# Expert turns with whole-row gathers transposed on TensorE, another row order in the gate and up panels, and a TensorE loop in place of unrolled turns

## The diff under test

Five things change together. The gate and up panels are read with `(k p)`: partition p holds row k*128 + p. The next turn's tokens are gathered as 128 whole rows of 4 KB by one indirect DMA, with one row number each. TensorE transposes them in eight 128x128 blocks into banks 6 and 7 and ScalarE copies these to `xg`; the VectorE block transposes are gone. The row-number matmuls become two of 8 columns and two of 72 columns in place of two of 144 columns (each of these is recorded as two). TensorE runs one loop over all turns but the last, with `hint_back_edge=True`.

```diff
@@ in_rows
-                n, width = (4, 512) if c == ECH - 1 else (2, 1024)
-                s_ = w[bass.ds(e, 1), :, c * 1024:c * 1024 + width].rearrange("a (p k) n -> p (a k) n", k=KT)
-                return s_[:, n * i:n * i + n, :]
+                if c == ECH - 1:
+                    s_ = w[bass.ds(e, 1), i * 512:i * 512 + 512, c * 1024:c * 1024 + 512]
+                else:
+                    s_ = w[bass.ds(e, 1), i * 256:i * 256 + 256, c * 1024:(c + 1) * 1024]
+                return s_.rearrange("a (k p) n -> p (a k) n", p=P)
@@ GpSimd, body
-                    for t in range(TILES):
-                        pool.indirect_dma_start(picked[:, t * 256:(t + 1) * 256], None, h2_rows.rearrange("r (q c) -> (r q) c", q=4),
-                                                bass.IndirectOffsetOnAxis(ap=gather_rows[:, t:t + 1].bitcast(U32), axis=0))\
-                            .then_inc(sem("rows_gathered"), 16)
+                    pool.indirect_dma_start(picked[:, :], None, h2_rows, bass.IndirectOffsetOnAxis(ap=gather_rows[:, :].bitcast(U32), axis=0))\
+                        .then_inc(sem("rows_gathered"), 16)
@@ ScalarE, body
+                gathered_sb(it * 2 + 2)
                 silu(used(GN + 8), True)
@@ VectorE, body
                 if not last:
                     dve.wait_ge(sem("numbers_read"), it + 1)
+                    select(it + 1)
                     select32(it + 1).then_inc(sem("sel_ready"), 1)
...
-                    next_turn_rows(it + 1, it + 2).then_inc(sem("numbers_read"), 1)
+                    next_turn_rows(it + 1, it + 2)
+                    dve.tensor_scalar(gather_rows[:, :], bank[6][:, 0:1], -1.0, 0.0, ALU.add, ALU.max).then_inc(sem("numbers_read"), 1)
                 hidden(it * ECH + 3, False, False)
-                if not last:
-                    dve.wait_ge(sem("rows_gathered"), it * 16 * TILES + 16 * TILES + 16)
-                    for t in range(TILES):
-                        i = dve.transpose(xg[:, t, :, :], picked[:, t * 256:(t + 1) * 256].rearrange("p (j k) -> p k j", k=KT))
-                    i.then_inc(sem("xg_ready"), 2)
@@ TensorE
             def row_numbers():
                 for b in range(TB):
-                    i = pe.matmul(bank[6][:, 0:TURNS * 2 * TILES], sel32[:, b, :], tilerow[:, b, :, :].rearrange("p e t -> p (e t)"),
+                    pe.matmul(bank[6][:, 0:NE], sel[:, b, :].bitcast(F32), rowno[:, b, :], start=b == 0, stop=b == TB - 1)
+                for b in range(TB):
+                    i = pe.matmul(bank[6][:, NE:NE + TURNS * TILES], sel32[:, b, :], tilerow[:, b, :, :].rearrange("p e t -> p (e t)"),
                                   start=b == 0, stop=b == TB - 1)
                 i.then_inc(sem("numbers_psum"), 1)
...
+            def gather_T():
                 for h in range(2):
-                    pe.wait_ge(sem("picked_ready"), 2)
                     for k in range(4):
-                        i = pe.transpose(bank[6 + h][:, k * P:(k + 1) * P], by_block[:, 4 * h + k], ident)
+                        d_ = slice((4 * h + k) * P, (4 * h + k + 1) * P)
+                        i = pe.transpose(bank[6 + h][:, k * P:(k + 1) * P], picked[:, d_], ident)
                     i.then_inc(sem("gath_psum"), 1)
...
                 gate_up(B_MOE + G3, it, 0, 4, False)
+                if not last:
+                    pe.wait_ge(sem("ehT_ready"), it * ECH + 3)
+                    pe.wait_ge(sem("rows_gathered"), it * 16 + 32)
+                    gather_T()
                 down(B_MOE + D2, it, it * ECH + 2, True, 0, 4, True, False, False)
...
-            for it in range(NE - 2):
-                body(it, False)
-            with pe.Fori(NE - 2, final) as it:
+            with nc.Fori(0, final, engines=[pe.engine], hint_back_edge=True) as it:
                 body(it, False)
             body(final, True)
```

More of the change, by code:

```diff
@@ L75, in table @@
     parts["iota32"] = j % TILE + 0 * i
-    parts["dump"] = np.where(j < TILES, 4 * (2 * SEQ + TILE * j + i % TILE), 0) + i // TILE
+    parts["dump"] = 4 * (2 * SEQ + TILE * j + i % TILE) + i // TILE
     at, out = 0, []
@@ L168, in trunk @@
     picked = at("picked", D, W0 + 16)
+    rowno = at("rowno", TB * NE, W0 + 30)[:, :].rearrange("p (b e) -> p b e", b=TB)
     rowcol = at("rowcol", 4, W0 + 30.125)
-    next_rows = at("next_rows", 2 * TILES, W0 + 30.25, I32)
-    gather_rows = next_rows[:, TILES:2 * TILES]
+    gather_rows = at("gather_rows", 1, W0 + 30.1875, I32)
+    next_rows = at("next_rows", TILES, W0 + 30.25, I32)
     scatter_rows = at("scatter_rows", TILES, W0 + 30.3125, I32)
     dest = at("dest", TB * TURNS, W0 + 30.5)[:, :].rearrange("p (b e) -> p b e", b=TB)
-    tilerow = at("tilerow", TB * TURNS * 2 * TILES, W0 + 30.75)[:, :].rearrange("p (b e t) -> p b e t", b=TB, t=2 * TILES)
+    tilerow = at("tilerow", TB * TURNS * TILES, W0 + 31)[:, :].rearrange("p (b e t) -> p b e t", b=TB, t=TILES)
     over1, over2, pos32 = (at(n_, TB * (TURNS + 1), W0 + kb)[:, :].rearrange("p (b e) -> p b e", b=TB)
@@ L178, in trunk @@
     y_rows = nc.dram_tensor("y_rows", [2 * SEQ + P, D], F32).ap()
-    xg_rows = at("xg", KT * SLOTS, W0 + 22)
-    xg = xg_rows[:, :].rearrange("p (t k s) -> p t k s", t=TILES, k=KT)
+    xg = at("xg", KT * SLOTS, W0 + 22)[:, :].rearrange("p (k s) -> p k s", k=KT)
     ylast = at("ylast", TILES * 256, W0 + 26)
@@ L190, in trunk @@
     late = at("late", 2 * P, W0 + 70)
-    iota32, dump = late[:, 0:P], late[:, P:P + 2 * TILES]
+    iota32, dump = late[:, 0:P], late[:, P:P + TILES]
     hTf = at("hTf", KT * SEQ, W0 + 34)[:, :].rearrange("p (k t) -> p k t", k=KT)
@@ L853, in picked_rows, with gathered_sb @@
                     act.copy(picked[:, h * 512:(h + 1) * 512], bank[6 + h]).then_inc(sem("picked_ready"), 1)
-            def gathered_sb():
+            def gathered_sb(done):
                 for h in range(2):
[L857 to L860, removed]
+                    act.wait_ge(sem("gath_psum"), done + (h + 1))
+                    act.copy(xg[:, 4 * h:4 * h + 4, :], bank[6 + h].rearrange("p (k s) -> p k s", k=4)[:, :, 0:SLOTS])\
+                        .then_inc(sem("xg_ready"), 1)
             def output_row(used, dst, name):
@@ L885, in _ @@
             picked_rows(0)
-            gathered_sb()
+            gathered_sb(0)
             silu(P_MOE + 8, True)
@@ L1277, in body @@
                     dve.wait_ge(sem("y_stored"), it * 48 + 112)
-                    dve.tensor_copy(scatter_rows[:, :], next_rows[:, 0:TILES]).then_inc(sem("scatter_rows_ready"), 1)
+                    dve.tensor_copy(scatter_rows[:, :], next_rows[:, :]).then_inc(sem("scatter_rows_ready"), 1)
                     dve.wait_ge(sem("scatter_rows_ready"), it + 2)
-                    next_turn_rows(it + 1, it + 2).then_inc(sem("numbers_read"), 1)
+                    next_turn_rows(it + 1, it + 2)
+                    dve.tensor_scalar(gather_rows[:, :], bank[6][:, 0:1], -1.0, 0.0, ALU.add, ALU.max).then_inc(sem("numbers_read"), 1)
                 hidden(it * ECH + 3, False, False)
-                if not last:
-                    dve.wait_ge(sem("rows_gathered"), it * 16 * TILES + 16 * TILES + 16)
-                    for t in range(TILES):
-                        i = dve.transpose(xg[:, t, :, :], picked[:, t * 256:(t + 1) * 256].rearrange("p (j k) -> p k j", k=KT))
-                    i.then_inc(sem("xg_ready"), 2)
                 if last:
@@ L1293, in next_turn_rows @@
                 dve.wait_ge(sem("numbers_psum"), count)
-                e_ = bank[6][:, 0:TURNS * 2 * TILES].rearrange("p (e t) -> p e t", t=2 * TILES)[:, bass.ds(turn, 1), :]
+                e_ = bank[6][:, NE:NE + TURNS * TILES].rearrange("p (e t) -> p e t", t=TILES)[:, bass.ds(turn, 1), :]
                 return dve.scalar_tensor_tensor(out=next_rows[:, :].unsqueeze(1), in0=e_, scalar=4.0, in1=dump.unsqueeze(1),
@@ L1346, in _ @@
             for b in range(TB):
-                i = dve.tensor_scalar(rowcol[:, b:b + 1], rowcol[:, 2:3], -1.0, 128.0 + b * P, ALU.mult, ALU.add)
+                i = dve.tensor_scalar(rowcol[:, b:b + 1], rowcol[:, 2:3], -1.0, 129.0 + b * P, ALU.mult, ALU.add)
             link(i)
             for b in range(TB):
+                dve.tensor_copy(rowno[:, b, :], rowcol[:, b:b + 1].broadcast_to([P, NE]))
                 i = dve.tensor_scalar(dest[:, b, 0:NE], oh2[:, b * NE:(b + 1) * NE], float(SEQ), rowcol[:, b:b + 1], ALU.mult, ALU.add)
@@ L1354, in _ @@
             link(i)
-            link(dve.scalar_tensor_tensor(out=dest, in0=dest, scalar=-2.0 * SEQ, in1=pos[:, :, 0:TURNS],
+            link(dve.scalar_tensor_tensor(out=dest, in0=dest, scalar=-2.0 * SEQ - 1.0, in1=pos[:, :, 0:TURNS],
                                           op0=ALU.add, op1=ALU.subtract))
[L1357 to L1368, removed]
+            dve.tensor_tensor(tilerow[:, :, :, 1], dest, over1[:, :, 0:TURNS], ALU.mult)
+            link(dve.tensor_tensor(tilerow[:, :, :, 2], dest, over2[:, :, 0:TURNS], ALU.mult))
```

(21 more changed lines are left out.)

## What the kernel has to compute

```python
def swiglu(h, w_gate, w_up, w_down):
    return (jax.nn.silu(h @ w_gate) * (h @ w_up)) @ w_down

def moe_swiglu(h, w_router, w_gate, w_up, w_down):     # w_gate, w_up [8, 1024, 3584], w_down [8, 3584, 1024]
    logits = (t @ w_router).astype(jnp.float32)        # t: 256 x 1024
    top_v, top_i = lax.top_k(logits, TOP_K)
    gates = jax.nn.softmax(top_v, axis=-1)
    comb = jnp.sum(jax.nn.one_hot(top_i, N_EXPERTS) * gates[..., None], axis=1)
    out = jnp.zeros_like(t)
    for e in range(N_EXPERTS):
        out = out + comb[:, e:e + 1] * swiglu(t, w_gate[e], w_up[e], w_down[e])
    return out.reshape(bsz, seq, dm)
```

## Where the time went without the edit

| | before |
|---|---|
| median of three runs | 1619.61 us (1614.62 to 1621.99) |
| the profiled execution's own time | 1619.61 us |
| span of the profile | 1617.6 us |
| PE busy | 1545.2 us, 96% |
| DVE / ACT / POOL busy | 562.0 / 381.2 / 186.1 us |
| mean granted clock | 0.985 |
| DMA mean over the span | 278 GB/s, 450.47 MB |

### Profiler output for the unedited kernel

One profiled execution on the slowest core, in us unless ns is written; L12 is line 12 of the kernel. 1 busy time (PEld: TensorE's weight loads), 2 busy tenths in 40 slices (PEclk: granted clock), 3 DMA queues, 4 the chain that ended last, 5 costly groups with the idle time before them and its releaser, 6 DMA issues.

```text
span 1617.6 us, 36353 instructions
## 1 busy us (share of the span) xinstructions
PE 1545.2 (96%) x16367; PEld 952.6 (59%) x16367; DVE 562.0 (35%) x809; ACT 381.2 (24%) x605; POOL 186.1 (12%) x182
## 2 busy tenths in 40 slices
PE   8799999998899998898999999999999999999997
PEld 6688999887777876662444443534534435335344
DVE  4654444557574847451202111211121112112113
ACT  5544333465454545310000000000000000000000
POOL 0100000105252523200000000000000000000100
PEclk9799999999999999999999999999999999999999
DMA  9227555543232200098999999999999999999993
GB/s 347 83 80 245 179 182 179 184 155 105 80 91 92 91 15 1 8 401 339 399 407 410 406 413 408 411 406 407 411 413 396 412 412 397 413 396 412 414 402 136
DMA packets 144879, 450.47 MB, mean 278 GB/s; under 512 B 10144, under 2 KB 41408, under 8 KB 130400
## 3 DMA queue, kind: packets, MB, share of 16 engines
q1 hardware_dynamic: 141200, 437.10, 70.3%
q0 software_dynamic: 3536, 11.14, 1.8%
HBM read 440.87 MB, written 7.34 MB: 277 GB/s over the span
## 4 chain that ended last, share of the span: by engine, by line
PE 87%; DVE 5%; ACT 3%; POOL 2%; SPq 1%; issue 1%; DMA 1%; DVEq 0%; POOLq 0%; ACTq 0%
PE banks L1884 36%; PE banks L1901 18%; PE banks L1412 8%; PE banks L1413 8%; PE banks L1414 8%; PE banks L1803 1%; PE banks L1813 1%; POOL qdec L529 1%; ACT whi L617 1%; DMA par<-in_attn_sinks_dram 1%; DVE TT L1189 1%; DVE cvall L1098 1%; SPq L392 1%; PE banks L1795 1%; PE banks L1841 1%
## 5 line engine op out<-in xcount | busy, mean ns | idle before, releaser
L1884 PE MATMUL banks<-ring,xg 128*32 128x512 f32 (+1 forms) x6144 | 586.3, 541 | 4.7 <-DVE ehid L1237 4.7
L1884 PEld LDWEIGHTS banks<-ring,xg 128*32 128x32 f32 x6144 | 198.9, 110 | 375.9 <-issue 333.8
L1237 DVE TENSOR_TENSOR ehid<-banks,esil 64x768 f32<-64x768 f32 (+1 forms) x64 | 89.6, 1401 | 722.7 <-ACT esil L848 722.3
L1901 PE MATMUL banks<-ring,ehT 128*32 128x256 f32 x5376 | 296.1, 379 | 0.0
L1901 PEld LDWEIGHTS banks<-ring,ehT 128*32 128x32 f32 x5376 | 173.4, 110 | 122.5 <-issue 9.8
L1412 PE MATMUL banks<-whi,xhi 128*128 128x256 f32 (+1 forms) x688 | 223.9, 325 | 7.5 <-DVE oall L1076 2.1
L848 ACT ACTIVATE esil<-banks 64x1536 f32<-64x1536 f32 (+1 forms) x32 | 41.0, 1282 | 785.7 <-PE banks L1884 785.7
L1413 PE MATMUL banks<-wlo,xhi 128*128 128x256 f32 (+1 forms) x688 | 218.5, 318 | 0.0
L1414 PE MATMUL banks<-whi,xlo 128*128 128x256 f32 (+1 forms) x688 | 218.3, 317 | 0.0
L918 DVE TENSOR_TENSOR wlo<-raw,whi 128x2048 fp32r<-128x2048 f32 x74 | 177.7, 2404 | 80.5 <-ACT whi L617 80.2
L617 ACT CAST whi<-raw 128x2048 fp32r<-128x2048 f32 x74 | 141.1, 1906 | 52.2 <-PE banks L1414 46.4
(11 more groups left out here) (305 smaller groups left out, 1300.9 us busy)
## 6 DMA issues: line engine op xcount, KB each, us to landing
ring<-in_moe_w_gate_dram SPq DMA_DIRECT2D x112, 1024.0 KB, 14.8
ring<-in_moe_w_up_dram SPq DMA_DIRECT2D x112, 1024.0 KB, 15.6
ring<-in_moe_w_down_dram SPq DMA_DIRECT2D x112, 1024.0 KB, 13.8
raw<-in_dn_w_in_dram SPq DMA_DIRECT2D x24, 1024.0 KB, 5.3
raw<-in_ffn_w_gate_dram SPq DMA_DIRECT2D x11, 1024.0 KB, 5.4
raw<-in_ffn_w_up_dram SPq DMA_DIRECT2D x11, 1024.0 KB, 6.0
raw<-in_ffn_w_down_dram SPq DMA_DIRECT2D x11, 1024.0 KB, 4.9
raw<-in_dn_w_o_dram SPq DMA_DIRECT2D x8, 1024.0 KB, 5.2
```

Source lines behind the costliest of these rows:

```text
L1237: i = dve.tensor_tensor(ehid[64 * s:64 * s + 64, 0:TILES * n_ // 2].rearrange("p (t k j) -> p t k j", t=TILES, k=k_), by_row(products, s), ...
L1884: last = pe.matmul(bank[t][TILE * q:TILE * (q + 1), 0:n_].rearrange("p (s c) -> p s c", s=2), xg[:, t, kt, :], w[q // 2][:, k, :, q % 2, : ...
L1901: i = pe.matmul(token_tile(4, t, q, 256), eT[:, h_:h_ + TILE], w[:, at_:at_ + 256], start=first and m == 0 and k == 0 and t % 2 == 0, stop ...
```

## Timing with the edit

Slower: a run takes 2.9% more time than it did.

The changed kernel takes 1666.4 us (median of four runs, 1663.09 to 1668.87) against 1618.87 us for the kernel before: ratio 1.0294, 95% interval 1.0264 to 1.0325. It is slower by 2.9%, not by the 0.7% that 1631 us stands for, and lies above the range of 1620 to 1650.

What follows compares the result with a forecast made beforehand. TensorE was taken to set the end in the expert turns. 1619.6 + 4 (transposes and row numbers) + 8 (jumps back) = 1632 us; the prediction was 1631 us, range 1620 to 1650.

Steps and rivals of the forecast that it cites:

- the price of a jump: TensorE's loop over the expert turns: six jumps back at 1 to 2 us each despite the hint, 8 us in all.
- The second part, the clock: TensorE's matmuls behind each jump back: the prediction named no lower clock and added no time for one.
- Transposes and row numbers: TensorE, each of seven turns: eight transposes add 0.9 us, row-number matmuls fall from 0.69 to about 0.4; net 4 us.
- The gather was hidden: Expert turns: gathered rows land in 6.4 us, before TensorE reaches its transposes, so the wait adds nothing.
- the three VectorE transposes: VectorE in the expert turns: nobody waited for them, so removing them brings nothing.
- register-valued waits: TensorE's loop body: free, as the earlier kernel's loop ran its body once at the same pace.
- The new row order of the panels: Gate and up panel loads: descriptor sizes unchanged, small rate changes hidden; if over 2% slower, DMA limits and time is 1650.
- The rival for no change: TensorE's loop: hint and queued work wholly hide the jump, only the transposes are left, 1624 us; chance of same 0.34.

## Review

### Why the prediction was wrong

**Main cause.** TensorE's loop now jumps back six times, and each jump stops TensorE for 3.4 to 5.7 us, 24.0 us in all; then the clock is at 1.2 GHz for most of 4 us, which makes the matmuls behind the jumps 11.9 us longer in all. That is 36 of the 48.6 us by which the spans differ. The loop alone, put into the kernel before, made it 43.3 us slower; unrolling the turns of the changed kernel brought it to 1627.56 us, 9.7 us above before. With two turns in a pass, and so two jumps in place of six, two idles were left (8.1 us) and the time was 1646.1 us.

**What makes the jump slow.** It depends on the load on the DMA engines. With the expert panels cut to an eighth of their bytes, the DMA share fell from about 1.0 to 0.20, and the same six jumps cost 5.6 us of idle in all, not 24.0, with no fall of the clock. The loop also raised the instruction packets from 129 to 140. The loop put alone into the kernel before gave 140 too, while the changed kernel with unrolled turns has 130; two jumps make 133, six without the hint 145. The traces show the packet of each jump: in all six idles of the changed kernel one packet of 16 KB starts, and TensorE runs again 2.8 to 2.9 us after its start. In the idle of 5.66 us the packet starts 2.8 us into the idle, in those of 3.4 to 3.8 us it starts 0.6 to 1.0 us into them. Under the light load it starts 2.0 to 2.6 us before the idle begins, so most of the fetch passes while TensorE still multiplies. So the stall is a wait for a fetch of instructions, and what the load adds is the delay of its start. Whether that delay arises in the DMA engines or in HBM, which the run lightened together, is not shown. The Trainium skill says under "Runtime: NRT & Kernel Launch", section "Instruction fetch mechanics", that a taken branch to a target outside the pages held at that time makes the engine wait for a DMA fetch of the page. The traces here agree with it: without a jump no idle, and with one, in the changed kernel, a packet of instructions starts 2.8 to 2.9 us before TensorE runs again; the idle was 0.9 us under the light load and about 4 us with full DMA engines.

**The step that failed** is the price of a jump. The prediction had the right mechanism (new instructions through full DMA engines, six times) and put 1 to 2 us on it, 8 us in all. It measured 4.0 us of idle and 2.0 us of slower matmuls on average, 36 us in all. The estimate had no row behind it: the kernel before ran TensorE's loop body only once. The second part, the clock, stood at nothing without a reason, though the trace of the kernel before has such a case. Ahead of the first turn TensorE waits 4.7 us for VectorE, and the matmuls behind that wait run at the lower clock (0.50 in the 4 us from 746.00); a later group of the same kind is shown below it:

```profile
745.95 23.75 PE banks L1884 x192
858.35 20.60 PE banks L1884 x192
```

That row prices the lower clock behind an idle of this length at about 3 us. And the hint did less than the prediction's 1 to 2 us a jump needed: with it the six idles were 24.0 us, without it 32.2 us, and the kernel without it took 1679.57 us.

**Transposes and row numbers** on TensorE: forecast about 0.6 us a turn, 4 us in all. They came to 1.5 us a turn, 10.9 us with the prologue, and the changed kernel with unrolled turns, which had only these costs, was 9.7 us slower than before. Two parts were mis-sized. The row numbers did not fall from 0.69 to 0.4 us but rose to 1.04. The prediction counted four matmuls of 144 columns as the trace records them, but two of 8 and two of 72 as the source writes them; recorded are four and four, so four became eight. And they cost little less for being narrow: in the chain four of 8 columns take 0.54 us, four of 72 take 0.50 and four of 144 take 0.69. And the transposes (1.02 us, forecast 0.9) made the next group of matmuls 0.14 us longer.

**The gather was hidden,** as forecast: no wait on the gathered rows shows up in the chain of the kernel with unrolled turns. The whole rows landed up to 9.0 us after issue, more than the 6.4 us taken from the quarter rows, but in the first turn they were issued at 805.3 us and TensorE came to the transposes only at 820.15. Also right: the three VectorE transposes were off the path, and register-valued waits cost nothing, as turns inside a pass of two ran at the pace of before.

**The new row order of the panels** was forecast to be free. Alone in the kernel before, it gave a ratio of 0.9994 (0.9983 to 1.0006).

**The rival for no change,** a fully hidden jump at 1624 us, was not what happened. Even the kernel with no jumps at all took 1627.56 us.

**Open:** why the packet of instructions starts later, and the idle is 4.4 to 4.9 us, with the loop in the kernel before, while five of the six idles in the changed kernel are 3.4 to 3.8. And why the last combine ran at the lower clock in two of the profiled kernels (7.85 us in the changed kernel, 8.36 with two turns in a pass) and took 5.36 in the six others, two of them with the same six jumps and full DMA engines: it is 2.5 us of the difference between the two spans here.

### What to carry to other kernels

Where TensorE sets the end and the DMA engines are full, count the jumps back of its loop and price each by the profile of a kernel that makes them: here 4 us of idle and 2 us at the lower clock, against 0.9 us of idle and 0.2 us behind it under light load. For the clock, look in the profile for any idle of like length and compare the matmuls behind it with the same group elsewhere. Unroll the turns that are certain and leave the loop for those that may not come, or put several turns into a pass; a prefetch hint took off a quarter of the idle, not all. When work moves onto the engine that sets the end, count its instructions as the trace records them, and not only their columns.

### What the runs showed of the hardware that was not expected

- A jump back on TensorE cost 0.75 to 1.12 us of idle with the DMA share at 0.20 and 3.4 to 5.7 us at about 1.0, both with the prefetch hint; without it 5.1 to 6.1 us at full load.
- The jump's instruction packet of 16 KB started 0.6 to 2.8 us into the idle at full load and 2.0 to 2.6 us before it at a share of 0.20. TensorE ran again 2.8 to 3.3 us after the start of the packet in all kernels with the hint; in the changed kernel, in six jumps, 2.8 to 2.9 us.
- After the six idles of 3.4 to 5.7 us the granted clock was 0.50 to 0.58 on average over the next 4 us; after one of 0.9 us it was 1.00, and the 192 matmuls took 20.81 us in place of 20.60.
- Fp32 matmuls against a 128x128 stationary tile took 256 ns with 8 columns, 275 with 72 and 286 with 144, and four in a row moved the chain on by 0.54, 0.50 and 0.69 us.
